# Product-key scores searched straight from PSUM instead of through a DRAM scratch, in a fused decoder step

**Profile.** The page is one execution under the profiler, slowest core; times in us unless marked ns, Lnnn a source line. Parts: engine busy times, 40 slices in busy tenths (PEclk is TensorE's granted clock), DMA queues, the critical chain, the costliest instruction groups (busy, mean ns, idle before and its releaser), DMA issues.

```text
span 3549.8 us, 30421 instructions
## 1 busy us (share of the span) xinstructions
PE 2245.9 (63%) x9719; PEld 985.7 (28%) x9719; DVE 2133.7 (60%) x4860; ACT 363.3 (10%) x757; POOL 2310.2 (65%) x2229
## 2 busy tenths in 40 slices
PE   7785976678568886765588864444454444454565
PEld 6573531155223443211165521101111011010111
DVE  2487877646666656677755566566656666665301
ACT  2112321000110221100000010000000000000000
POOL 0144557666677766777756677777777777777665
PEclk9897987799779998977688876777667767666798
DMA  8788769999999999999989999999999999999998
GB/s 282 186 305 289 264 213 384 389 369 407 360 396 402 371 358 342 392 394 386 387 336 376 353 387 375 356 371 369 376 353 358 381 371 369 365 354 356 354 371 300
DMA packets 372669, 1251.85 MB, mean 353 GB/s; under 512 B 37879, under 2 KB 41359, under 8 KB 372495
## 3 DMA queue, kind: packets, MB, share of 16 engines
q0 software_dynamic: 304784, 1109.40, 82.9%
q1 hardware_dynamic: 45551, 96.47, 7.7%
q10 hardware_dynamic: 22176, 44.04, 3.4%
HBM read 1228.70 MB, written 21.67 MB: 352 GB/s over the span
## 4 chain that ended last, share of the span: by engine, by line
POOL 31%; PE 29%; DMA 19%; issue 13%; DVE 3%; another core or an unknown queue 2%; ACT 1%; DVEq 1%; SPq 0%; ACTq 0%; POOLq 0%
POOL v_ring L821 16%; POOL u_ring L804 14%; DMA v_ring<-in_v_table_dram,eidt 14%; PE bank L1717 12%; PE bank L1635 5%; PE bank L1553 4%; PE bank L1536 3%; PE bank L1611 2%; DMA u_ring<-in_v_table_dram,eidt 1%; DMA u_ring<-in_u_table_dram,eid 1%; DMA wring<-in_w_out_dram 1%; DMA wring<-in_w_in_dram 1%; DVE u_ring L1355 1%; POOL u_ring L821 1%
## 5 line engine op out<-in xcount | busy, mean ns | idle before, releaser
L1717 PE MATMUL bank<-v_ring,act_x 128*32 128x512 f32 x3984 | 1205.0, 826 | 1018.3 <-DMA v_ring<-in_v_table_dram,eidt 872.1
L1355 DVE CUSTOM_DVE_ANT_0 u_ring<-u_ring,h 128x1024 f32<-128x1024 f32 x1056 | 1279.5, 1225 | 877.7 <-DMA u_ring<-in_u_table_dram,eid 661.2
L821 POOL DMA_INDIRECT v_ring<-in_v_table_dram,eidt x996 | 1088.5, 1093 | 572.5 <-issue 257.8
L804 POOL DMA_INDIRECT u_ring<-in_u_table_dram,eid x1024 | 1111.9, 1086 | 476.8 <-issue 303.2
L1717 PEld LDWEIGHTS bank<-v_ring,act_x 128*32 128x32 f32 x3984 | 267.0, 136 | 1873.5 <-issue 1861.8
L1635 PE MATMUL bank<-hbuf,wring 128*128 128x128 f32 (+1 forms) x1984 | 258.6, 291 | 24.4 <-issue 24.2
L1635 PEld LDWEIGHTS bank<-hbuf,wring 128*128 128x128 f32 x1984 | 247.4, 205 | 58.6 <-issue 58.2
L1553 PE MATMUL bank<-zc,dring 128*128 128x384 f32 x496 | 197.1, 524 | 16.4 <-ACT dring L851 10.5
L1536 PE MATMUL bank<-hbuf,wring 128*128 128x384 f32 (+2 forms) x448 | 153.3, 501 | 18.5 <-DMA wring<-in_w_in_dram 14.3
L1611 PE MATMUL bank<-wring,mixt 128*128 128x512 f32 (+1 forms) x256 | 128.6, 655 | 0.0
L1379 DVE TENSOR_TENSOR scratch<-bank,mod 128x512 f32<-128x512 f32 x18 | 11.6, 687 | 192.5 <-remote 154.0
(11 more groups left out here) (239 smaller groups left out, 1676.6 us busy)
## 6 DMA issues: line engine op xcount, KB each, us to landing
u_ring<-in_u_table_dram,eid POOLq DMA_INDIRECT x1024
wring<-in_w_out_dram ACTq DMA_DIRECT2D x16, 1024.0 KB
wring<-in_w_query_dram ACTq DMA_DIRECT2D x16, 1024.0 KB
v_ring<-in_v_table_dram,eidt POOLq DMA_INDIRECT x996
wring<-in_w_in_dram ACTq DMA_DIRECT2D x10, 1024.0 KB
xr<-in_x_prompt_dram SPq DMA_DIRECT2D x16, 512.0 KB
score_scratch<-s_mem SPq DMA_DIRECT2D x32, 256.0 KB
s_mem<-score_scratch SPq DMA_DIRECT2D x32, 256.0 KB
```

The lines of the kernel that those rows point to most:

```text
L804: pool.indirect_dma_start(u_ring[:, n % NU], None, u_table[0], bass.IndirectOffsetOnAxis(ap=col, axis=0)).then_inc(u_in[n % NU], 16)
L821: pool.indirect_dma_start(place, None, v_table[0], bass.IndirectOffsetOnAxis(ap=eidt[:, b % RING, t:t + 1], axis=0)).then_inc(landed, 16)
L1355: dve.tensor_tensor_reduce(u_ring[:, n % NU], u_ring[:, n % NU], h2[:, b % 2], 1.0, 0.0, ALU.mult, ALU.add, dot[:, b % 2, k:k + 1]).then_i ...
L1717: last = pe.matmul(acc[h][j * S:(j + 1) * S, :], act_x[:, i % 2, j, a:a + S], v_place(n)[0][:, h * HALF:(h + 1) * HALF], start=(c == 0), s ...
```

**Old kernel.**

- time, median of 3 runs: 3537.92 us (3531.64 to 3549.11)
- the profiled execution: its time, its span: 3551.57 us, 3549.8 us
- PE (TensorE) busy: 2245.9 us, 63%
- DVE (VectorE) busy: 2133.7 us, 60%
- POOL (GpSimd) busy: 2310.2 us, 65%
- gathers on the 16 DMA engines (queue 0): 1109.40 MB, 82.9% of the span
- transfers that SyncE issues (queue 1): 96.47 MB, 7.7%
- stores to, and loads from, the score scratch: 32 and 32, of 256.0 KB each

**Computes.**

```python
q = (hf @ w_query).reshape(-1, 8, 2, 128)                 # 8 heads, 2 halves
s = jnp.einsum('nhpk,hpmk->nhpm', q, sub_keys)            # 128 scores for each half
sv, si = lax.top_k(s, 16)
comb = (sv[:, :, 0, :, None] + sv[:, :, 1, None, :]).reshape(-1, 8, 256)
cidx = (si[:, :, 0, :, None] * 128 + si[:, :, 1, None, :]).reshape(-1, 8, 256)
fv, fpos = lax.top_k(comb, 16)
eid = jnp.take_along_axis(cidx, fpos, axis=-1)            # 128 experts for each token
gate = jax.nn.softmax(fv, axis=-1)
...
a = jnp.einsum('phkd,pd->phk', u_table[ex], hx)           # rows of 1,024 float32, gathered
act = jax.nn.gelu(a, approximate=False) * gx
out = jnp.einsum('phk,phkd->pd', act, v_table[ex])
```

**Change tried.** Blocks 2 to 8: VectorE searches the best 16 of the four halves in the PSUM bank itself, in the slot after the one in which TensorE made the scores, and keeps the 16 values and 16 indices in SBUF until the block's turn; only the remaining pieces of the search are spread later. Their scores are no longer copied, stored or loaded. Block 1's scores are copied to SBUF and stay there. Scores of consecutive parts stand at least two slots apart in the layout (one ahead of block 8's), and group 2's room on TensorE per slot goes from 4.4 to 4.6. Each block's pieces begin up to six slots later. Ahead of pass 0, TensorE computes modulations 4 and 5 before its convolution, and the scores of part 2 of block 0 before those of part 0 of block 1.

```diff
...
 NG = len(GROUPS)
 GROUP_OF = {b: g for g, bs in enumerate(GROUPS) for b in bs}
 PASSES = [[bs[i:i + 2] for i in range(0, len(bs), 2)] for bs in GROUPS]
-ROOM = [None, 4.8, 4.4]
+ROOM = [None, 4.8, 4.6]
 MAXP = 3 * P
 MAXN = MAXP + S
 W_IN, W_OUT, W_Q = (2, 1, 0), (0, 1), (0, 1, 2, 3)
...
 
 
 
-SCORES = [(0, 0), (1, 0), (0, 1), (1, 1), (2, 0), (2, 1), (3, 0), (3, 1)]
+
+SCORES = [(0, 0), (1, 0), (2, 0), (0, 1), (1, 1), (2, 1), (3, 0), (3, 1)]
 SCORES += [(part, b) for bs in GROUPS[1:] for part in range(PARTS) for b in bs]
 SCORE_NO = {x: i for i, x in enumerate(SCORES)}
-SPILLS = [x for x in SCORES if x[1]]
-SPILL_NO = {x: i for i, x in enumerate(SPILLS)}
 TOPS = [(part, b) for b in range(NB + 1) for part in range(PARTS)]
 TOP_NO = {x: i for i, x in enumerate(TOPS)}
 
...
     return out
 
 
+def first_piece(b):
+    return 0 if b < 2 else 2
+
+
 def top_steps(todo):
 
     out = []
     for i, x in enumerate(todo):
         was = todo[i - 1:i]
-        out += [("top", *x, 0)] + [("exp", *w) for w in was] + [("top", *x, 1), ("top", *x, 2)] + [("nrm", *w) for w in was]
+        out += [("top", *x, j) for j in range(first_piece(x[1]), 1)] + [("exp", *w) for w in was]
+        out += [("top", *x, j) for j in range(max(1, first_piece(x[1])), 3)] + [("nrm", *w) for w in was]
         last = [w[1] for w in was if w[0] == PARTS - 1]
         out += [("turn", b) for b in last] + [("top", *x, i) for i in range(3, PIECES)] + [("turned", b) for b in last]
     b = todo[-1][1]
...
     out += [("in", g, m, h, c) for m in range(3) for h in range(2) for c in range(G)] + [("box", g)]
     out += [("conv", g, c, i) for c in range(G) for i in range(4)]
     out += [("pool", g, c) for c in range(G)]
-    out += [("mean", g), ("gap", 1), ("centre", g), ("gap", 1), ("square", g), ("gap", 1), ("var", g), ("gap", 1), ("silu", g), ("gap", 1)]
+    out += [("mean", g), ("gap", 2 if g == 1 else 1), ("centre", g), ("gap", 1), ("square", g), ("gap", 1), ("var", g), ("gap", 1), ("silu", g), ("gap", 1)]
     for n, bl in enumerate(PASSES[g]):
         out += [("out", b, n, i, h) for i in range(2) for h in range(2) for b in bl]
         for b in bl:
...
     def cost(i):
         if i[0] in COST_BLOCK:
             return COST_BLOCK[i[0]] * sum(rows(b) for b in GROUPS[i[1]]) / P
-        return COST.get(i[0], 0)
+        return COST.get(i[0], 0) / (2 if i[0] == "q" and i[2] == SB else 1)
 
     def fill(items, at, room):
 
...
             if i[0] == "gap":
                 at = max(at, last + i[1])
                 continue
+            if i[0] == "s":
+                at = max(at, scored.get("last", 0) + (2 if i[2] < SB else 1))
             while load[at] >= (room if at >= NCH else 8):
                 at += 1
             slots[at].append(i)
             load[at] += cost(i)
             last = at
             if i[0] == "s":
-                scored[i[1:]] = at
+                scored[i[1:]] = scored["last"] = at
         return at
 
     def spread(items, s0, s1):
...
             if i[0] == "gap":
                 at = max(at, last + i[1])
                 continue
-            if i[0] == "top" and i[3] == 0 and i[1:3] in scored:
-                at = max(at, scored[i[1:3]] + 4)
+            if i[0] == "top" and i[3] == first_piece(i[2]) and i[1:3] in scored:
+                at = max(at, scored[i[1:3]] + 1)
             last = int(at)
             slots[last].append(i)
             if i[0] == "top":
                 at += max(s1 - at, 1) / n
                 n -= 1
+        return last
 
     at = 5
     for g in range(1, NG):
...
         at = fill(steps, at, ROOM[g])
     spread(top_steps([(part, 0) for part in range(1, PARTS)]), 0, 18)
     slots[5] += [("exp", 0, 0), ("nrm", 0, 0)]
-    for b in range(1, NB):
-        spread(top_steps([(part, b) for part in range(PARTS)]), 18 + 30 * (b - 1), 18 + 30 * b)
-    spread(top_steps([(part, SB) for part in range(PARTS)]), 18 + 30 * LAST, NB * NCH - 3)
+    last = 0
+    for b in range(1, NB + 1):
+        last = spread(top_steps([(part, b) for part in range(PARTS)]), max(last, 24 + 30 * (b - 1)), min(24 + 30 * b, NB * NCH - 3))
     return slots
 
 
...
         st = sb("st", [P, 6])
         qt = sb("qt", [P, 2, 4, P])
         s_mem = sb("s_mem", [P, 4, 4, NKEY])
-        s_sb, s_out = s_mem[:, 0:2], s_mem[:, 2:4]
+        tops = sb("tops", [P, PARTS, 2, 4 * K])
         work = sb("work", [P, 2 * K * K])
         comb, comb_rep, s_rep = work[:, 0:K * K], work[:, K * K:2 * K * K], work[:, K * K:K * K + NKEY]
         hot = work[:, :].rearrange("p (a b c) -> p a b c", a=2, b=K)
...
 
         def s_at(part, b):
 
-            return s_sb[:, TOP_NO[part, b] % 2] if b else s0[:, part]
+            return ps[7].rearrange("p (a m) -> p a m", a=4) if b > 1 else s_mem[:, part] if b else s0[:, part]
+
+
+
+        TOP_MEM = {2: 4, 3: 0, 4: 1, 5: 2, 6: 3, 7: 4, SB: 0}
+
+        def best(part, b):
+
+            if b < 2:
+                return sv[:, :, :], si[:, :, :]
+            q = TOP_MEM[b]
+            m = tops[:, part] if q == 4 else s_mem[:, q].rearrange("p a m -> p (a m)").rearrange("p (r v k) -> p r v k", r=PARTS, v=2)[:, part]
+            return m[:, 0].rearrange("p (a k) -> p a k", a=4), m[:, 1].bitcast(U32).rearrange("p (a k) -> p a k", a=4)
 
         def norm_tile(b):
 
...
 
 
         transfers = [[] for _ in range((NB + 1) * NCH)]
-        spilled, loaded_at = {(part, 1): 0 for part in range(PARTS)}, {}
         for s_, todo in enumerate(steps):
             for step in todo:
                 kind = step[0]
...
                         transfers[s_ + 2].append(("mod2",))
                 elif kind == "turn2" and step[1] < LAST:
                     transfers[s_ + 1].append(("xr", XNO["x1", step[1]] + 2))
-                elif kind == "s":
-                    transfers[s_ + 1].append(("spill", *step[1:]))
-                    spilled[step[1:]] = s_ + 1
                 elif kind == "state_out":
                     transfers[s_ + 1].append(("state", step[1]))
         transfers[12].append(("mod",))
-        for s_, todo in enumerate(steps):
-            for step in todo:
-                if step[0] == "top":
-                    part, b, i = step[1:]
-                    n = TOP_NO[part, b] + 2
-                    if i == 3 and n < len(TOPS) and n >= PARTS + 2:
-                        at = max(s_ + 1, spilled[TOPS[n]] + 1)
-                        transfers[at].append(("scores", *TOPS[n]))
-                        loaded_at[TOPS[n]] = at
-                    elif i == 0 and n >= PARTS + 4:
-                        assert loaded_at[part, b] < s_, (part, b)
-
         def tile_source(i):
 
             t = TILES[i]
...
                 for q in range(P // rows(p)):
                     n = rows(p)
                     sp.dma_start(h2[q * n:(q + 1) * n, p % 2], h2_dram[p, 0:n]).then_inc(h2_in, 16)
-
-            def spill(part, b):
-                n = SPILL_NO[part, b]
-                sp.wait_ge(s_taken, SCORE_NO[part, b] + 1)
-                sp.dma_start(s_dram[b, part], s_out[:, n % 2].rearrange("p a m -> p (a m)")).then_inc(s_stored[n % 2], 16)
-
-            def scores_load(part, b):
-                i, n = TOP_NO[part, b], SPILL_NO[part, b]
-                sp.wait_ge(s_stored[n % 2], 16 * (n // 2 + 1))
-                if i >= PARTS + 2:
-                    sp.wait_ge(s_used, i - 1)
-                sp.dma_start(s_sb[:, i % 2].rearrange("p a m -> p (a m)"), s_dram[b, part]).then_inc(s_in[i % 2], 16)
 
             def y_load(b):
                 sp.wait_ge(x1_stored[b % 2], 16 * (b // 2 + 1))
...
                     x1_store(1)
                     xr_load(4)
                     xr_load(5)
-                elif i == TILE_NO["q", 0, 3, 1]:
-                    spill(0, 1)
-                elif i == TILE_NO["ada", 10, 0]:
-                    spill(1, 1)
-                elif i == TILE_NO["ada", 11, 0]:
-                    spill(2, 1)
-                elif i == FIRST:
-                    spill(3, 1)
-            for part in range(2):
-                scores_load(part, 1)
             sp.dma_start(pool_sample[0, :, 0:PS - TS, :], state_pool[0, :, TS:PS, :]).then_inc(st_stored, 16)
             sp.dma_start(conv_sample[0, :, 0:CS - TS, :], state_conv[0, :, TS:CS, :]).then_inc(st_stored, 16)
 
...
                         x1_store(t[1])
                     elif t[0] == "h2":
                         h2_store(t[1])
-                    elif t[0] == "spill":
-                        spill(*t[1:])
-                    elif t[0] == "scores":
-                        scores_load(*t[1:])
                     elif t[0] == "state":
                         state_store(t[1])
                     elif t[0] == "gt1":
...
 
             def take_scores(part, b):
                 act.wait_ge(s_ps, SCORE_NO[part, b] + 1)
-                to = s0[:, part]
-                if b:
-                    n = SPILL_NO[part, b]
-                    if n >= 2:
```

(67 more changed lines are left out.)

**Effect.** Run time went up by 1.3%.

The kernel got slower: 3577.16 us median (3572.04 to 3596.35, 10 runs) against 3538.19 us for the kernel before on the same chip. The ratio is 1.0127, with a 95% interval of 1.0099 to 1.0154: 45 us lost (0.0127 x 3538), where 40 us were to be won.

A forecast was written before the change was run, and what follows sets the result against it. Waits through TensorE, VectorE and weights bound the kernel up to about 550 us, then the DMA engines; 40 (transfers) + 5 (first scores) - 5 (bunched search) = 40 us gained, giving 3498 us, range 3465 to 3540 us 8 times in 10.

The forecast's parts named there:

- the freed transfers: From about 550 us on, 58 of the 64 removed score transfers, 15.2 MB at 375 GB/s, save 40 us.
- the order of the first scores: Ahead of pass 0, part 2's query and scores fill TensorE's idle gap: 8.3 us off what follows, 5 us counted.
- the bunched search: In 28 slots VectorE searches 5.8 us or more at a stretch; 5 us lost, including block 1's first part found later.
- the six buffers and the v tiles already queued should cover most of that: In slots with scores, these cover most of the time VectorE frees no u buffers; 5 us allowed, shared with block 1.
- the strongest way to the other side: VectorE overruns 11 us score slots, TensorE waits, GpSimd stops: 84 us, about 3582 us; slower by over 0.5% given 0.11.

**Why the prediction was wrong.**

It forecast 3498 us: 40 us for the freed transfers, 5 us for the order of the first scores, and 5 us taken off for the bunched search. The kernel took 3577 us, 1.0127 of before.

**The main cause is the row of four searches in VectorE's slot.** VectorE frees the six u buffers, in program order with its other work. Where it makes a row of searches and then that slot's other pieces, no u tile ends for long: 15.8 us in one slot read closely (2104.0 to 2119.8 us), and on average 12.2 us from the end of one dot product to the start of the next, over the 28 slots with a row. GpSimd, which issues u and v gathers in one order, stops at the full u ring (30.3 us of such waits in the stretch with the last scores, slots 144 to 177; none there before), and the DMA engines run dry behind it (0.53 busy in the 5 us behind that one slot). With the same searches put one by one between the u tiles of a slot, one slot later, the ratio fell from 1.0127 to 1.0024: 36 us. Four in a row again in that kernel, with nothing else changed, brought it back to 1.0077: about 19 us are the row's alone (5 to 33, an estimate from the two intervals; the two kernels ran on different chips, each against the kernel before there). With three of the four searches left out the ratio was 0.9968, but that takes VectorE's work away with the row. The size follows the length of the stretches: counting in the traces, over slots 47 to 177, how often VectorE was busy with other work for over 8 us between the end of one dot product and the start of the next gives 5 times before, 21 after (up to 15.5 us), 4 with the row standing behind the second u tile, apart from the slot's other pieces (but 32 times over 6.5 us, against 9 before), and 5 with the searches between the tiles.

The other half of the 36 us, between 1.0077 and 1.0127, was not tried alone. The traces show two things that lengthen the stretch there. Of the 12.2 us, against 9.3 us with the row by itself one slot later, the slot's other pieces take 2.3 us, and waiting for scores that TensorE has not yet made 1.0 us (28 us in all, most of it in six of the 28 slots; with the row by itself 1.7 us in all). By these counts the pieces are the larger part; what each costs is not shown.

The step that failed was "the six buffers and the v tiles already queued should cover most of that", with 5 us for it. I had the search of a slot right (5.8 us and more; the row shown takes 7.5 us with the gaps), but not that pieces stand behind it, nor how little the two rings cover. A stop of GpSimd stood in the prediction as the strongest way to the other side, at 3 us for each of 28 slots, 84 us; the runs give 36 us, 1.3 us a slot. That its total, 3582 us, lies so near the 3577 us measured is luck: it set 84 us of loss against 40 us of freed transfers. Its path was another, too: there the bank stays full and TensorE waits. In the trace TensorE waited for VectorE to empty that bank for 1.8 us in all, and GpSimd stopped at the u ring.

**The freed bytes were worth a fraction of 40 us.** The step was: the DMA engines are 0.98 busy at 375 GB/s, so they set the pace, and a byte taken away is time gained. Nearly all of the transfers (15.7 of 16.8 MB) taken out of the kernel before, with nothing else of the change, gave 7 us (ratio 0.9981, at most 16 us, and perhaps none); done twice, they cost 13 us (1.0037, at most 21 us). Even the most that the intervals allow is about half of the 40. My reading is that the busy share counts the time that packets take, and with six buffers in each ring there are nearly always gathers queued, so that it stays near 1 also where another engine sets the pace. The Trainium skill says in "Perfetto Trace Analysis", section "Identifying the Most-Contended Engine", that DMA occupancy misleads as a measure, because there are 16 engines. The two runs agree: a share of 0.97 to 1.00 in the stretches from 731 to 3253 us and, by the ratios, a third of the forecast price or less. Why it is so little stays open. A part may be where the transfers fell: 28 of the 32 stores ran in the two stretches with scores, where TensorE has queries and scores beside the v tiles; in the later one it waited for v tiles for only 19.9 of 280 us (1800 to 2080 us), against 374.8 of 850 us in a stretch without scores (2350 to 3200 us), at a DMA share of 0.97 in both. But it can't be all: in the earlier one TensorE waited 75.2 of 335 us, and 12 of the 32 loads ran from 2093 us on, where it does wait. That explanation was not tried by itself. (By the trace eight and not six of the 64 transfers fell before 550 us; that changes the forecast term by about 1 us.)

**The layout was priced at nothing and cost 21 us.** Score steps two slots apart, pieces later and a higher room on TensorE, in the kernel with its scores still in DRAM: ratio 1.0060 (13 to 29 us). I read the layout only as a means for the bunched search.

**The order of the first scores gave nothing.** The step was: TensorE sits idle from 180.7 to 208.3 us, and part 2's query and scores go into that gap. That misread the chain, which ran through VectorE there: TensorE was at work until 197.8 us and idle for 10.5. The query and scores did fill most of that, but the first dot product came at 211.8 us instead of 208.3: what ended the gap, VectorE's norm of block 1, came 3.5 us later too (209.10 us against 205.63). For 2.7 us the norm waited for a square root on ScalarE, which stood behind the copies of part 2's query and scores, so the work put into the gap itself held up what ended it.

Waiting for scores is not the main cause: the kernel with one search waited longer for them (41.0 us against 27.5) and was the fastest; inside the rows it may have a share, as said above. Neither is PSUM: a MAX8 took 300 ns from it and 295 from SBUF. Added up, the row with what stands around it (+1.0 points), the layout (+0.6) and the transfers (-0.2) make 1.4 points, against 1.27 measured, within their intervals.

**What to carry to other kernels.**

An engine that frees a ring for an in-order issuer has a longest stretch that it may spend on other work; moving work to it without adding any can cost time if the work comes in one row, so put it between the ring's tiles. A DMA share near 1 with several buffers in flight does not say that bytes set the pace: take one kind of transfer out, or do it twice, before a change is built on its price.

**What the runs showed of the hardware.**

The packets of the gathers took longer in total where the DMA engines were used less: 2943 us of 16 engines' time before (82.9% of 3549.8), 2970 us after (82.6% of 3595.7), for the same 304784 packets, and 2928 us with the score transfers done twice (82.3% of 3558.2). So the busy time of a queue is not a fixed price by its bytes.

The same kernel differed by up to 0.8% between chips (before: 3538, 3524 and 3552 us), which is more than most of the effects here; only ratios on one chip show them.
